# Reordering two hand-overs between stages and finishing two sample gates later, in a one-core decoder step

## The chip, the cores and the metric

The kernel runs on one core of one Trainium2 chip. The metric is the device time of one execution in microseconds. The kernel before takes 947.01 us, the median of three runs (946.09 to 949.28). Its five compute streams are TensorE (PE), VectorE (DVE), ScalarE (ACT), GpSimd (POOL) and SyncE (SP), which here only issues transfers. Each runs its own instructions in program order, and they meet at semaphores.

## The reference, cut to what matters

One inference step of a two-layer decoder, in float32, for 512 prompt rows and 8 sample rows (each with 1024 cached tokens in pages of 128). The width is 1024, heads have 64 columns.

```python
# layer 0: retention (8 heads) and stick-breaking attention (8 heads)
z = _rmsnorm(x, norm_g) @ w_in
rq, rk, rv, rg, sq, sk, sv, sg = jnp.split(z, 8, axis=-1)
o_ret = _head_groupnorm(o_ret, ret_gn_g)
# stick-breaking, per block of 128 queries
z = jnp.einsum('bqhd,bkhd->bhqk', qi, k) * d ** -0.5
lm = jnp.where(mask, jax.nn.log_sigmoid(-z), 0.0)
la = jax.nn.log_sigmoid(z) + lax.cumsum(lm, axis=3, reverse=True) - lm
a = jnp.where(mask, jnp.exp(la), 0.0)
mix = jnp.concatenate([o_ret * jax.nn.silu(rg), o_sb * jax.nn.silu(sg)], axis=-1)
x = x + mix @ w_out
# layer 1: sparse attention of three branches, mixed by sigmoid gates
z = _rmsnorm(x, norm_g) @ w_in
q, kc, vc, ks, vs, kw, vw, gate, bgate = _split_cols(z, IN1_SIZES)
gates = jax.nn.sigmoid(bgate)
y = x + (o * jax.nn.silu(gate)) @ w_out
```

## The kernel before, in words

The program is written by hand, engine by engine. The order of the work on each engine is the order of its code; nothing is scheduled by a tool. The 512 prompt rows are four tiles of 128 rows (`NT = 4`), and the 8 sample rows are a fifth row group, number `NT`, in `z`, the buffer of projected values. `ps` is PSUM, eight banks; `work`, `arena`, `wring`, `xres` are regions of SBUF that stages use in turn, `wring` for the weights that the SP queue streams in.

**Layer 0, projections.** `w_in` is done in chunks of 512 columns. The last one, `RG`, is the gate of retention; `SG` is the gate of the other branch. For each chunk TensorE does four tiles (`project_tile`, L750) and then the sample rows (`project_rows`, L759). ScalarE copies each result out of PSUM (L1369), with SiLU for the two gate chunks, and raises `bank_free`, which gives the bank back to TensorE. Since ScalarE holds one set of function tables at a time, SiLU and the exp/log functions need a table load between them (`ACT_TABLE_LOAD`); `preload_act_table_set` (L1385) asks for one ahead of its first use. During the tiles of `RG` TensorE also turns (transposes) the first pair of stick-breaking heads.

**First attention.** Stick-breaking runs in `SB_STEPS`, 16 steps `n`: four head pairs `i`, and four key blocks in each. A step passes through `front(n)` on TensorE (scores, L888), `tail_of(n)` on ScalarE (`softplus_tail`, L1336 to L1338: exp, log, and what goes with them), VectorE's softplus and masks, `tails(n)` on TensorE (the cumulative sums as matmuls with triangular constants, L898), `weights(n)` on ScalarE (exp, L1442), VectorE's mask, and `values(n)` on TensorE (L915); after the four blocks of a pair, VectorE's `mix` multiplies by the gate (L1801). `front(n+2)` stands at the end of step `n` and waits for the exp of step `n`, since it takes that step's banks. Between these pieces TensorE does the prompt's retention (`retention`, `ret_turn` L821, `ret_scores` L829), the next head pair's turning (`sb_turn`, copied by ScalarE, L1449) in steps with `j == 1`, and, in `sample_pages(n)`, four cached pages of the samples' stick-breaking (L926, which reads `zs`, the attention weights that ScalarE has made by an exp at L1453, mark `ds_a`). The samples' retention needs four products summed over partitions, `rs_sums` (L808); ScalarE copies the sums (L1409), transfers bring them back as rows (`rs_row`, `rs_back`), and VectorE ends the branch in `rows_center` and, at retention step 15, `rows_gate`: statistics, gain, times the gate `sec(NT, RG)` (L1768). The buffer of those rows is `B_rs`. The outputs of both branches are then projected by `w_out`.

**Layer 1.** Six column chunks `c` with four parts each, then the sample rows. The last chunk holds the last 256 columns of the output gate (SiLU) and the 48 columns of the branch gates `BG` (sigmoid). ScalarE evacuates at L1521 and, for the sample rows, L1529, where `parts` lists what function takes which columns and the last chunk takes them in reversed order. L1531 then preloads the exp table.

**Second attention.** `NUNIT = 64` units `n`: eight head pairs, in each four query tiles for the selected and four for the window branch. A unit goes through `scores` on TensorE (L1033), `row_max` on VectorE (L2021 causal mask, L2023 maxima), `exp` on ScalarE (L1546), `gate_weight` on VectorE (L2030 reciprocal, L2031 times the branch gate), `scale` on GpSimd (L689), `turn_p` on TensorE (L1184), `copy_p` on ScalarE (L1557) and `values` on TensorE. `exp` runs two units ahead, `copy_p` one behind. `cmp_scores` (L1204) and `cmp_weights` (L2047) are the compressed branch, once in eight units. The samples' attention is placed by tables of steps between the units; its values come in from unit 32 on (`VALUE_STEPS`), and VectorE ends them at L2098 and later lines.

`Marks` are counters on one semaphore per engine for steps of the samples' work (`sample_act` is ScalarE's). `st.done` makes VectorE wait for its own instruction before the next one.

## Time and profile before

| | |
|---|---|
| median of 3 runs (lowest to highest) | 947.01 us (946.09 to 949.28) |
| the profiled execution | 944.18 us |
| its span | 942.5 us |
| TensorE busy | 898.2 us (95%) |
| VectorE busy | 485.3 us (51%) |
| ScalarE busy | 292.7 us (31%) |
| GpSimd busy | 249.2 us (26%) |

The span is the time from the first to the last recorded instruction; the execution's own time is a little longer. In the chain of waits, which follows back from the last instruction what released what, TensorE holds 83% of the span, VectorE 6% and ScalarE 3%. A timeline lists an engine's work by start (us from the span's start), with duration, and in brackets the idle time just before it and whose work ended that idle time. A float32 matmul of the program stands as two records in the trace, so counts of TensorE rows are twice those of the code. The granted clock is a share of full speed (1.00 is 2.4 GHz, 0.50 is 1.2 GHz). The first gap below is the hand-over from the layer-0 projections to the first attention, about 250 to 269 us; the second is the one from the layer-1 projections to the second attention, about 655 to 662 us. Line numbers are those of the kernel before, unless said otherwise.

### The profile page before, as it was taken

What the parts mean: (1) busy time and instruction counts of PE and PEld (TensorE: products, weight loads), DVE (VectorE), ACT (ScalarE), POOL (GpSimd) and SP (SyncE); (2) the same over time, 40 slices, a digit from 0 to 9 for tenths busy, and PEclk for the clock granted to TensorE, in tenths of its full rate; (3) what the DMA queues carried; (4) which work ended last, traced back from release to release, by engine and by line L of the source; (5) the groups of instructions that cost most, each with busy time, mean ns of one, the idle gap of its engine ahead of it and who ended that gap; (6) DMA issues with size and microseconds to landing.
All of it is one profiled execution on the core that took longest, in us unless ns stands there. A gap on an engine that the chain in (4) does not pass through costs nothing.

```text
span 942.5 us, 15873 instructions
## 1 busy us (share of the span) xinstructions
PE 898.2 (95%) x5224; PEld 482.2 (51%) x5224; DVE 485.3 (51%) x965; ACT 292.7 (31%) x716; POOL 249.2 (26%) x353
## 2 busy tenths in 40 slices
PE   8999999999899999999999999998899998888998
PEld 5444444444456554454565676566545444444444
DVE  1147778779545653122233262724677776678211
ACT  6101111013365550032101110433565555655000
POOL 0000222310024430430424242000443346356000
PEclk9999999999999999999999999999899998999999
DMA  9333665684345467762414142030122134032211
GB/s 354 101 141 111 225 227 169 206 293 110 90 136 173 151 215 273 223 168 92 149 32 147 34 145 88 14 92 12 41 62 68 51 90 152 1 91 79 100 39 46
DMA packets 82487, 117.61 MB, mean 125 GB/s; under 512 B 21006, under 2 KB 45790, under 8 KB 82094
## 3 DMA queue, kind: packets, MB, share of 16 engines
q1 hardware_dynamic: 61824, 78.87, 25.4%
q0 software_dynamic: 10944, 29.41, 10.7%
q10 hardware_dynamic: 9648, 8.41, 2.8%
q8 instruction: 42, 0.69, 0.3%
q14 instruction: 29, 0.24, 0.1%
HBM read 108.70 MB, written 11.36 MB: 127 GB/s over the span
## 4 chain that ended last, share of the span: by engine, by line
PE 83%; DVE 6%; ACT 3%; issue 3%; DMA 2%; POOL 1%; SPq 1%; POOLq 1%; ACTq 0%; DVEq 0%
PE ps L750 26%; PE ps L1010 11%; PE ps L1016 6%; PE ps L1314 6%; PE ps L759 4%; PE ps L1033 4%; PE ps L1072 3%; PE ps L948 3%; PE ps L1184 3%; PE ps L1195 2%; DVE work L2023 2%; PE ps L1050 1%; PE ps L898 1%; PE ps L1227 1%; ACT z L1546 1%
## 5 line engine op out<-in xcount | busy, mean ns | idle before, releaser
L750 PE MATMUL ps<-wring,arena 128*128 128x512 f32 x448 | 195.3, 594 | 1.5 <-issue 1.5
L750 PEld LDWEIGHTS ps<-wring,arena 128*128 128x128 f32 x448 | 84.1, 190 | 103.9 <-issue 103.9
L689 POOL TENSOR_TENSOR z<-z,work 128x1024 f32<-128x1024 f32 (+1 forms) x64 | 80.1, 1254 | 154.1 <-DVE work L2031 153.3
L1010 PE MATMUL ps<-wring,z 128*128 128x512 f32 (+2 forms) x320 | 108.4, 494 | 0.0
L1546 ACT ACTIVATE z<-ps,work 128x512 f32<-128x512 f32 (+3 forms) x128 | 66.3, 524 | 72.4 <-DVE work L2023 69.4
L1369 ACT ACTIVATE z<-ps 128x512 f32<-128x512 f32 (+1 forms) x64 | 27.4, 433 | 181.8 <-PE ps L750 147.6
L1010 PEld LDWEIGHTS ps<-wring,z 128*128 128x128 f32 x320 | 55.4, 192 | 44.5 <-issue 42.9
L364 POOL DMA_DIRECT2D arena<-cache_sb_k x64 | 34.4, 537 | 161.7 <-DVE work L1666 137.7
L1871 DVE TENSOR_TENSOR arena<-ps,consts 128x512 f32<-128x512 f32 x32 | 30.4, 1024 | 84.0 <-PE ps L1050 84.0
L1828 DVE TENSOR_TENSOR xres<-xres,ps 128x512 f32<-128x512 f32 (+1 forms) x32 | 15.5, 485 | 86.5 <-PE ps L1314 38.9
L2023 DVE TENSOR_REDUCE work<-ps 128x1 f32<-128x512 f32 (+3 forms) x128 | 56.8, 486 | 2.2
L1033 PE MATMUL ps<-arena,wring 64*128 64x512 f32 (+3 forms) x256 | 53.2, 493 | 4.2 <-ACT z L1546 4.2
L1016 PE MATMUL ps<-z,wring 128*128 128x512 f32 x128 | 56.6, 595 | 0.0
L1314 PE MATMUL ps<-wring,z 128*128 128x512 f32 x128 | 55.5, 594 | 0.8 <-DVE z L2106 0.8
L1184 PE MATMUL ps<-consts,z 128*128 128x128 f32 x320 | 50.6, 290 | 4.9 <-ACT arena L1557 3.4
L1666 DVE TENSOR_TENSOR work<-arena 128x512 f32<-128x512 f32 x64 | 44.3, 692 | 20.7 <-DMA arena<-cache_sb_k 11.0
L1557 ACT ACTIVATE arena<-ps 128x512 f32<-128x512 f32 (+3 forms) x128 | 49.0, 439 | 16.8 <-PE ps L1184 16.8
L1184 PEld LDWEIGHTS ps<-consts,z 128*128 128x128 f32 x320 | 36.2, 145 | 33.9 <-issue 22.0
L1195 PE MATMUL ps<-arena,z 128*64 128x128 f32 (+3 forms) x256 | 49.3, 466 | 0.6 <-DVE z L2106 0.6
L1668 DVE TENSOR_REDUCE work<-work 128x512 f32 x64 | 43.9, 686 | 9.7 <-DVE work L1666 2.7
L2021 DVE TENSOR_TENSOR ps<-ps,consts 128x256 f32<-128x256 f32 x64 | 27.5, 430 | 36.9 <-PE ps L1033 36.7
L1314 PEld LDWEIGHTS ps<-wring,z 128*128 128x128 f32 x128 | 24.2, 190 | 31.5 <-issue 29.9
(325 smaller groups left out, 1263.4 us busy)
## 6 DMA issues: line engine op xcount, KB each, us to landing
wring<-w_in SPq DMA_DIRECT2D x12, 2048.0 KB, 10.6
arena<-cache_sb_k POOLq DMA_DIRECT2D x64, 256.0 KB, 3.0
arena<-cache_sb_v SPq DMA_DIRECT2D x64, 256.0 KB, 3.6
wring<-w_out SPq DMA_DIRECT2D x3, 2048.0 KB, 8.1
arena<-cache_sel_k SPq DMA_DIRECT2D x64, 64.0 KB, 1.8
consts<-aux SPq DMA_DIRECT2D x1, 2315.5 KB, 16.1
xres<-x_prompt SPq DMA_DIRECT2D x4, 512.0 KB, 9.5
wring<-w_in SPq DMA_DIRECT2D x2, 1024.0 KB, 8.5
```

The lines of the kernel that those rows point to most:

```text
L689: nc.gpsimd.tensor_tensor(P_u(n), P_u(n), bc(coef(n).unsqueeze(2), [P, 2, (NT - n % NT) * P]), ALU.mult).then_inc(n_scaled, 1)
L750: mm = pe.matmul(ps[:, t, 0:width], stat, mov, start=(k == 0), stop=(k == KT - 1))
L1010: mm = pe.matmul(ps[:, bank, at:at + w], normed1(k, t), wring[:, slot, k, lo:lo + w], start=(k == 0), stop=(k == KT - 1))
L1016: mm = pe.matmul(ps[:, bank, :], wring[:, slot, k, lo:lo + P], xn1[:, k // 2, k % 2, 0:SEQ], start=(k == 0), stop=(k == KT - 1))
L1033: mm = pe.matmul(ps[:, 2 * (n % 2) + u, 0:(t + 1) * P], qTs[halves(u), i % 2, t * P:(t + 1) * P], Kd[halves(u), br, i // 4, 0:(t + 1) * P] ...
L1184: mm = pe.transpose(ps[:, 4 + u, s * P:(s + 1) * P], P_u(n)[:, u, s * P:(s + 1) * P], ident)
L1195: mm = pe.matmul(ps[halves(u), 6, t * P:SEQ], z[:, t, col:col + DH], PT[:, br, u, PT_cols(t)], start=(n % 8 == 0), stop=(n % 8 == 7), skip ...
L1314: mm = pe.matmul(ps[:, t, :], gateT(k)[:, t * P:(t + 1) * P], wring[:, 1 - u, k, :], start=(k == 0), stop=(k == KT - 1))
L1546: nc.scalar.activation(P_u(n)[:, u], ps[:, 2 * (n % 2) + u, 0:(t + 1) * P], ACT.Exp, bias=nmax(n)[:, u:u + 1], accum_out=dens(n)[:, u:u + ...
L1557: nc.scalar.activation(arena[:, lo:lo + (t + 1) * 3 * P].rearrange("p (s x) -> p s x", x=3 * P)[:, :, 0:P], ps[:, 4 + u, 0:(t + 1) * P].re ...
L1666: TT(tmp.rearrange("p (a c) -> p a c", a=1), pages[:, u:u + 1, :], qbc[:, bass.ds(r // 2, 1), :], ALU.mult).then_inc(page_free, 1)
L2023: RED(nmax(n)[:, u:u + 1], ps[:, b + u, 0:(t + 1) * P], AX.X, ALU.max, negate=True).then_inc(n_max, 1)
```

## The change

On TensorE, `front(0)` moves ahead of the sample rows of chunk `RG`, and `rs_sums` from behind `tails(0)` to ahead of it, right behind `front(1)`. The waits for `zeroed` and `ds_a` move with the work that needs them, into `sample_pages(0)`. `front(0)` and `front(1)` wait for the two tiles whose banks they take instead of for all four.

On ScalarE, the preload of the exp/log table and the whole of `tail_of(0)` move ahead of the copies of the sample rows of `RG`. These copies would need the SiLU table, so they become plain copies, and the gate of the 8 sample rows is finished later: at retention step 14 ScalarE makes exp(-gate) of 8x512, and VectorE, in `rows_gate` at step 15, adds 1, takes the reciprocal and multiplies the gate by it. In the same way the samples' last 256 gate columns of layer 1 are copied plainly, ahead of the sigmoid; ScalarE makes exp(-gate) of 8x256 at unit 48 of the second attention, and VectorE adds, takes the reciprocal and multiplies at unit 52. The number of table loads in ScalarE's program falls from 17 to 16. GpSimd's and SP's orders are unchanged.

```diff
-        marks_act = Marks(sem("sample_act"), ["r_QT", "i_exp", "i_T", "sk_exp"])
+        marks_act = Marks(sem("sample_act"), ["r_QT", "i_exp", "i_T", "sk_exp", "g_exp"])
...
+        late_gate, late_exp = z[0:NB, NT, 5 * CH:BG], z[0:NB, NT, 0:BG - 5 * CH]
...
+        gate_exp = B_rs[0:NB, HW:2 * HW]
...
                     i, s = SB_STEPS[n]
                     lo, _ = sb_banks(n)
-                    pe.wait_ge(sb_a, n - 1) if n >= 2 else pe.wait_ge(bank_free, 5 + 5 * RG + NT)
+                    pe.wait_ge(sb_a, n - 1) if n >= 2 else pe.wait_ge(bank_free, 5 + 5 * RG + 2 + 2 * n)
                     pe.wait_ge(sb_T, 2 * i + 2)
                     for u in range(2):
                         mm = pe.matmul(ps[:, lo + u, 0:(NT - s) * P], kT_s(i, halves(u))[:, s * P:(s + 1) * P],
...
                 def sample_pages(n):
 
+                    if n == 0:
+                        pe.wait_ge(zeroed, 1)
+                        pe.wait_ge(ds_a, 1)
                     for j in range(4 * n, 4 * n + 4):
                         if j % NPG == 0:
                             pe.wait_ge(ds_om, j // NPG + 1)
...
                         ds_sums()
                         pe.wait_ge(bank_free, 5 + 5 * RG + 2)
                         sb_turn(0, 0)
+                front(0)
                 project_rows(RG, RG % 2, xnT_ready, 0)
-                front(0)
                 front(1)
-                pe.wait_ge(zeroed, 1)
-                pe.wait_ge(ds_a, 1)
+                rs_sums()
 
                 def out0_tile(t, ks):
...
                     i, j = n // NT, n % NT
                     turning = j == 1 and i + 1 < NHP
                     tails(n)
-                    if n == 0:
-                        rs_sums()
                     if turning:
                         pe.wait_ge(*((ret_T, 2), (ret_attm, 4), (ret_S, 4))[i])
                         sb_turn(i + 1, 4)
...
                 act.sem_inc(bank_free, 5)
                 norm_x(0)
 
+                def tail_of(n):
+
+                    i, s = SB_STEPS[n]
+                    lo, hi = sb_banks(n)
+                    dst = ln_s(n, s)
+                    act.wait_ge(sb_z, n + 1)
+                    act.wait_ge(sb_sp, n - 1) if n > 1 else None
+                    softplus_tail(ps[:, lo:hi, 0:(NT - s) * P], dst, sb_ln)
+
                 for n in range(NCHUNK0):
                     if n == 0:
                         act.wait_ge(xn_ready, 5)
                         act.wait_ge(xnT_ready, 5)
                     for t in range(NT + 1):
+                        if n == RG and t == NT:
+                            nc.scalar.preload_act_table_set(LOG_EXP)
+                            tail_of(0)
                         act.wait_ge(mm_done, 5 * n + t + 1)
                         for row, a, e in (quarters(0, CH) if t == NT else [(0, 0, CH)]):
                             ins_ = nc.scalar.activation(sec(t, n)[:, a:e], ps[row:row + rows[t], t, 0:e - a],
-                                                        ACT.Silu if n in (SG, RG) else ACT.Copy)
+                                                        ACT.Silu if n == SG or (n == RG and t < NT) else ACT.Copy)
                         ins_.then_inc(bank_free, 1)
                     if n in (SQ, SK):
                         act.wait_ge(ssq_ready, n + 1)
...
                         act.wait_ge(ds_scores, 1)
                         softplus_tail(zs, lnz, ds_ln)
 
-                nc.scalar.preload_act_table_set(LOG_EXP)
                 def ret_copies(t):
 
                     act.wait_ge(ret_turned, t + 1)
...
                     if n in (3 * NT + 1, 3 * NT + 2):
                         mix_copy(n - 3 * NT + 1)
                     if n == 3 * NT + 2:
+                        act.wait_ge(rs_back, 32)
+                        nc.scalar.activation(gate_exp, sec(NT, RG), ACT.Exp, scale=-1.0).then_inc(rs_row, 1)
                         act.wait_ge(gn_sum, NT + 1)
                         rsqrt(stats[0:NB, 40:48], DH, gn_rstd, NT + 1)
-
-                def tail_of(n):
-
-                    i, s = SB_STEPS[n]
-                    lo, hi = sb_banks(n)
-                    dst = ln_s(n, s)
-                    act.wait_ge(sb_z, n + 1)
-                    act.wait_ge(sb_sp, n - 1) if n > 1 else None
-                    softplus_tail(ps[:, lo:hi, 0:(NT - s) * P], dst, sb_ln)
 
                 def weights(n):
...
                     nc.scalar.activation(qT_s(i), ps[:, bank, :], ACT.Copy, scale=SCALE).then_inc(sb_T, 1)
                     nc.scalar.activation(kT_s(i), ps[:, bank + 1, :], ACT.Copy).then_inc(sb_T, 1)
 
-                tail_of(0)
                 act.wait_ge(ds_lasum, 1)
                 nc.scalar.activation(zs, zs, ACT.Exp).then_inc(ds_a, 1)
                 tail_of(1)
...
                         ins_.then_inc(bank_free, 1)
                         fetch(4 * c + t)
                     act.wait_ge(mm_done, 5 * n + NT + 1)
-                    for a, e, f in reversed(parts) if c == 5 else parts:
+                    for a, e, f in parts:
+                        f = ACT.Copy if c == 5 and f == ACT.Silu else f
                         for row, a2, e2 in quarters(a, e):
                             ins_ = nc.scalar.activation(z[0:NB, NT, c * CH + a2:c * CH + e2], ps[row:row + NB, NT, 0:e2 - a2], f)
                     ins_.then_inc(bank_free, 1)
...
                     if n == 43:
                         st.done(nc.scalar.activation(P_win, P_win, ACT.Exp, bias=stats[:, 9:10], accum_out=stats[:, 13:14]))
                         nc.scalar.activation(stats[:, 14:16], stats[:, 6:8], ACT.Exp).then_inc(*marks_act.next("sk_exp"))
+                    if n == 48:
+                        act.wait_ge(r_sent, 64)
+                        nc.scalar.activation(late_exp, late_gate, ACT.Exp, scale=-1.0).then_inc(*marks_act.next("g_exp"))
                     if n in VALUE_STEPS and VALUE_STEPS[n] + 3 < NB:
                         b = VALUE_STEPS[n] + 3
                         load_window("cache_win_v", b, vsets[b % 3][2], sv_used, b - 2, sv_loaded[b % 3])
...
                 def rows_gate():
 
                     o = B_rs[0:NB, 0:HW]
+                    dve.wait_ge(rs_row, 2)
+                    st.done(TS(gate_exp, gate_exp, 1.0, None, ALU.add))
+                    st.done(nc.vector.reciprocal(gate_exp, gate_exp))
+                    st.done(TT(sec(NT, RG), sec(NT, RG), gate_exp, ALU.mult))
                     dve.wait_ge(gn_rstd, NT + 1)
                     st.done(TT(heads(o), heads(o), bc(stats[0:NB, 40:48].unsqueeze(2), [NB, H, DH]), ALU.mult))
                     st.done(TT(o, o, cst("gain_ret", NB), ALU.mult))
...
                         sample_turn(PTURN_STEPS[n])
                     if n in VALUE_STEPS:
                         sample_values(VALUE_STEPS[n])
+                    if n == 52:
+                        dve.wait_ge(*marks_act.at("g_exp"))
+                        st.done(TS(late_exp, late_exp, 1.0, None, ALU.add))
+                        st.done(nc.vector.reciprocal(late_exp, late_exp))
+                        st.done(TT(late_gate, late_gate, late_exp, ALU.mult))
                     if i < 4:
                         for b, q in KEY_STEPS.get(j, [])[1:2]:
                             sample_keys(2 * i + b, q)
```

ScalarE at the first gap, before. The copies into `z` are those of chunk `RG` (128 rows a tile, 8 sample rows); `sb_z` counts fronts, `mm_done` projections, `ds_lasum` and `rs_sum` belong to the samples.

```order
L1369 ACTIVATE z<-ps 128x512 [waits mm_done] x4
L1369 ACTIVATE z<-ps 8x128 [waits mm_done]
L1369 ACTIVATE z<-ps 8x128 x3
L1385 ACT_TABLE_LOAD
L1336 ACTIVATE work<-ps 128x256 [waits sb_z]
L1337 ACTIVATE work<-work 128x256 [waits act_step]
L1338 ACTIVATE work<-work 128x256 [waits act_step]
L1453 ACTIVATE work<-work 128x512 [waits ds_lasum]
L1336 ACTIVATE work<-ps 128x512 [waits sb_z]
L1337 ACTIVATE work<-work 128x512 [waits act_step]
L1338 ACTIVATE work<-work 128x512 [waits act_step]
L1442 ACTIVATE wring<-ps 128x256 [waits sb_masked]
```

After (the same engine and place):

```order
L1384 ACTIVATE z<-ps 128x512 [waits mm_done] x4
L1380 ACT_TABLE_LOAD
L1339 ACTIVATE work<-ps 128x256 [waits sb_z]
L1340 ACTIVATE work<-work 128x256 [waits act_step]
L1341 ACTIVATE work<-work 128x256 [waits act_step]
L1384 ACTIVATE z<-ps 8x128 [waits mm_done]
L1384 ACTIVATE z<-ps 8x128 x3
L1459 ACTIVATE work<-work 128x512 [waits ds_lasum]
L1339 ACTIVATE work<-ps 128x512 [waits sb_z]
L1340 ACTIVATE work<-work 128x512 [waits act_step]
L1341 ACTIVATE work<-work 128x512 [waits act_step]
L1449 ACTIVATE wring<-ps 128x256 [waits sb_masked]
```

The table load and block 0's three instructions have moved ahead of the sample rows' four copies; everything else stands as it did.

TensorE at the same place, before (L759 the sample rows' projection, L888 `front`, L898 `tails`, L808 `rs_sums`, L821 the retention's turning):

```order
L759 MATMUL ps<-wring,arena 8x128 x31
L888 MATMUL ps<-xres 128x128 [waits sb_T,bank_free]
L888 MATMUL ps<-xres 128x128
L888 MATMUL ps<-xres 128x256 [waits sb_T,bank_free]
L888 MATMUL ps<-xres 128x256
L898 MATMUL ps<-xres,consts 128x128 [waits sb_sp,ds_a,zeroed]
L898 MATMUL ps<-xres,consts 128x128
L808 MATMUL ps<-arena,consts 2x512 [waits rs_t]
L808 MATMUL ps<-arena,consts 2x512 x3
L821 MATMUL ps<-consts,z 128x128 [waits bank_free,sections_ready]
L821 MATMUL ps<-consts,z 128x128 x7
L926 MATMUL ps<-arena,work 8x512 [waits vpage_loaded0,ds_om]
```

After (L891 is `front`, L762 the projection, L811 `rs_sums`, L901 `tails`, L932 `sample_pages`):

```order
L891 MATMUL ps<-xres 128x128 [waits sb_T,bank_free]
L891 MATMUL ps<-xres 128x128
L762 MATMUL ps<-wring,arena 8x128 [waits bank_free,xnT_ready]
L762 MATMUL ps<-wring,arena 8x128 x31
L891 MATMUL ps<-xres 128x256 [waits sb_T,bank_free]
L891 MATMUL ps<-xres 128x256
L811 MATMUL ps<-arena,consts 2x512 [waits rs_t]
L811 MATMUL ps<-arena,consts 2x512 x3
L901 MATMUL ps<-xres,consts 128x128 [waits sb_sp]
L901 MATMUL ps<-xres,consts 128x128
L824 MATMUL ps<-consts,z 128x128 [waits bank_free,sections_ready]
L824 MATMUL ps<-consts,z 128x128 x7
```

Block 0's scores stand ahead of the sample rows, the retention sums ahead of the first tails, and the wait for `ds_a` and `zeroed` has gone from `tails(0)` to the first page product.

ScalarE at the second gap, before (L1521 the last tile's branch gates, L1529 the sample rows):

```order
L1521 ACTIVATE z<-ps 128x2x48 [waits mm_done]
L1529 ACTIVATE z<-ps 8x48 [waits mm_done]
L1529 ACT_TABLE_LOAD
L1529 ACTIVATE z<-ps 8x128 x2
L1531 ACT_TABLE_LOAD
L1563 DMA arena<-cache_win_k 128x4x128 [waits cm_turned,kz_ready]
```

After:

```order
L1527 ACTIVATE z<-ps 128x2x48 [waits mm_done]
L1536 ACTIVATE z<-ps 8x128 [waits mm_done]
L1536 ACTIVATE z<-ps 8x128
L1536 ACTIVATE z<-ps 8x48
L1538 ACT_TABLE_LOAD
L1570 DMA arena<-cache_win_k 128x4x128 [waits cm_turned,kz_ready]
```

One load of two has gone, and the sigmoid has moved behind the copies.

VectorE at `n == 52` of the second attention, after (L2035 and L2037 are `row_max`, of units 54 and 55 here; L2044 and L2045 are `gate_weight`, of unit 53; L2148 to L2150 are new):

```order
L2037 TENSOR_REDUCE work<-ps 128x1 [waits dve_step]
L2037 TENSOR_REDUCE work<-ps 128x1
L2044 RECIPROCAL work<-work 128x2 [waits n_p]
L2045 TENSOR_TENSOR work<-work,z 128x2 [waits dve_step]
L2148 TENSOR_SCALAR z<-z 8x256 [waits sample_act]
L2149 RECIPROCAL z<-z 8x256 [waits dve_step]
L2150 TENSOR_TENSOR z<-z 8x256 [waits dve_step]
L2035 TENSOR_TENSOR ps<-ps,consts 128x2x128 [waits n_s,dve_step]
L2037 TENSOR_REDUCE work<-ps 128x1 [waits dve_step]
L2037 TENSOR_REDUCE work<-ps 128x1
```

The three new instructions stand between `gate_weight(53)` and `row_max(55)`, where in the order before the one follows the other directly.

## Rows read from the trace of the kernel before

**Rows 1.** Page, part 2: granted TensorE clock in 40 slices, in tenths.
```profile
PEclk9999999999999999999999999999899998999999
```

**Rows 2.** Timeline, ScalarE, first gap: start, us, work, count, [idle before, releaser].
```profile
251.19 0.60 ACT L1369 ACTIVATE z<-ps 128x512 f32<-128x512 f32 x1 [8.86 <-PE ps L750]
...
253.09 1.11 ACT L1369 ACTIVATE z<-ps 8x128 f32<-8x128 f32 x4 [1.30 <-PE ps L759]
...
254.21 1.28 ACT L1385 ACT_TABLE_LOAD   x1
...
260.29 2.39 ACT L1409 ACTIVATE arena<-ps 2x512 f32<-2x512 f32 x4 [0.87 <-PE ps L808]
...
264.02 0.81 ACT L1336 ACTIVATE work<-ps 128x768 f32<-128x768 f32 x1 [0.23 <-PE ps L888]
```

**Rows 3.** Timeline, TensorE, first gap.
```profile
252.95 0.93 PE L888 MATMUL ps<-xres 64*128 64x128 f32 x8
...
257.85 0.68 PE L898 MATMUL ps<-xres,consts 128*128 128x128 f32 x4 [3.97 <-DVE xres L1790]
...
258.46 1.79 PE L808 MATMUL ps<-arena,consts 128*2 128x512 f32 x8
...
268.09 1.16 PE L829 MATMUL ps<-wring 64*128 64x128 f32 x16 [0.40 <-ACT xres L1449]
```

**Rows 4.** Windows, TensorE: stretch, its us, busy us (count), clock, DMA share, GB/s.
```profile
258.00:260.00 2.00, 2.00 (x12) 0.66 0.04 8
...
260.00:262.00 2.00, 2.00 (x12) 0.50 0.00 0
...
780.00:790.00 10.00, 7.24 (x33) 0.71 0.83 269
...
800.00:806.00 6.00, 3.88 (x24) 1.00 0.00 1
```

**Rows 5.** Timeline, ScalarE and TensorE, second gap.
```profile
655.87 0.20 ACT L1529 ACTIVATE z<-ps 8x48 f32<-8x48 f32 x1 [4.06 <-PE ps L759]
...
656.08 1.28 ACT L1529 ACT_TABLE_LOAD   x1
...
657.94 1.28 ACT L1531 ACT_TABLE_LOAD   x1
...
660.83 0.71 PE L1033 MATMUL ps<-arena,wring 64*128 64x256 f32 x4 [4.17 <-ACT z L1546]
```

**Rows 6.** Timeline, TensorE: the same scores just behind the gap and one head later.
```profile
661.47 1.91 PE L1204 MATMUL ps<-arena,wring 128*128 128x32 f32 x8
...
689.14 1.08 PE L1204 MATMUL ps<-arena,wring 128*128 128x32 f32 x8
```

**Rows 7.** Source lines of VectorE: duration ns min/median/max, first and last start, forms.
```profile
L2030 DVE RECIPROCAL work<-work x64: 148/155/166, 660.7 to 870.9; 128x2 f32<-128x2 f32 x64
...
L2047 DVE RECIPROCAL work<-work x8: 203/203/204, 671.9 to 861.2; 128x8 f32<-128x8 f32 x8
...
L1669 DVE TENSOR_SCALAR work<-work x1: 427/427/427, 207.5 to 207.5; 128x512 f32<-128x512 f32 x1
```

**Rows 8.** Timeline, VectorE, at the end of the first attention.
```profile
357.33 0.68 DVE L1768 TENSOR_TENSOR z<-z,arena 8x512 f32<-8x512 f32 x1
...
366.63 0.69 DVE L1801 TENSOR_TENSOR z<-z,ps 128x512 f32<-128x512 f32 x1 [8.62 <-PE ps L915]
```

**Rows 9.** Timeline around unit 52 of the second attention.
```profile
839.64 0.43 DVE L2021 TENSOR_TENSOR ps<-ps,consts 128x256 f32<-128x256 f32 x1 [0.47 <-PE ps L1033]
...
840.07 3.33 POOL L689 TENSOR_TENSOR z<-z,work 128x1024 f32<-128x1024 f32 x2
...
840.70 2.73 DVE L2031 TENSOR_TENSOR work<-work,z 128x2 f32<-128x2 f32 x1
...
842.78 0.60 ACT L1557 ACTIVATE arena<-ps 128x512 f32<-128x512 f32 x1 [1.49 <-PE ps L1184]
...
847.80 0.43 DVE L2021 TENSOR_TENSOR ps<-ps,consts 128x256 f32<-128x256 f32 x1 [1.21 <-PE ps L1033]
```

## The prediction, made before the changed kernel ran

> **What bounds the kernel now.** TensorE is busy for almost the whole span and its granted clock is near full throughout, with two dips that show in the fortieths [rows 1]. So the end is set by TensorE nearly everywhere, and a change that takes no work from TensorE can gain only where TensorE stands still, or runs at the lower of its two clock levels. I read the chain of waits first (it runs on TensorE except at hand-overs), then the timelines of the two hand-overs between stages that the change touches, then the granted clock there.
>
> First gap, between the layer-0 projections and the first attention. TensorE ends the projections, computes both first score blocks, and then stands still for 3.97 us until VectorE has made the softplus of block 0 [rows 3]. What VectorE waits for is ScalarE: it copies the last 128-row tile at 251.19 to 251.79, waits 1.30 us for the eight sample rows, copies these, loads the exp/log table for 1.28 us, and only then starts block 0 [rows 2]. After that ScalarE stays the slow one. It idles another 0.87 us until TensorE's retention sums L808 are done, and 0.23 us for the third score block [rows 2]. TensorE gets the lead back at L829, which waits for ScalarE until 268.09 [rows 3].
>
> Second gap, from the layer-1 projections to the second attention. ScalarE gets the last sample rows at 655.87, takes a sigmoid, loads a table (1.28 us), does two SiLU pieces, loads the exp table (1.28 us), and starts the first exp. TensorE waits 4.17 us for it [rows 5].
>
> **The change, part by part.** *First gap.* In the order of ScalarE, table load and tail 0 now stand between the last tile and the sample rows. Between 251.79 and the third tail at 264.02 it has the same pieces as before, one table load included; what can go is its idle time there, 1.30 + 0.87 + 0.23 = 2.40 us [rows 2]. Does it all go? The 1.30: tail 0 needs front(0), which TensorE now issues right behind the last tile, and both fronts together take 0.93 us [rows 3], so it is done before the 1.28 us table load is. The sample rows are then finished long before ScalarE asks for them. The 0.87: the four L808 sums stand ahead of tails(0), directly behind front(1), so they are done before ScalarE reaches its copies of them. They took 1.79 us at the lower clock [rows 3], and they push tails(0) back to about the moment when VectorE delivers; nobody but ScalarE's exp of block 0 waits for that, and it has two other steps ahead of it. The 0.23: front(2) waits for that exp, which comes earlier. What is late next: ScalarE still, with no holes, and the turning of the second head pair now waits for ScalarE's copies. L829 then starts 2.4 us earlier, and what follows in the stage is tied to it by page buffers and semaphores. GpSimd waits for the sample rows' copies, which come about 1 us later than before, but its first product is used far later. Ends of this term: 0, if pages or another absolute time hold the stage, and 2.6 if the pieces also overlap a little better. I take 2.4.
>
> *Second gap.* The eight rows' gate is now copied raw, ahead of the sigmoid, so one load is gone. The row costs 1.28 us, and the next instruction begins 0.02 us behind it: 1.30 us [rows 5]. The first exp needs VectorE's maximum of unit 0, which is ready before. The page buffers and GpSimd's scaling follow exp. I take 1.30.
>
> The Trainium skill (ScalarE: Activation LUTs, What ACT_TABLE_LOAD costs) puts a switch of sets at 1.28 us for the load plus about 1.38 us for a drain. The rows here show the load and no drain behind it. By the page the gap would give 2.66 and the whole sum would be 1.36 us better.
>
> *The late retention gate, last step of the first attention.* ScalarE's exp of 8x512 stands ahead of its wait for the row statistics and costs nothing. VectorE gets an add, a reciprocal and a product of 8x512. The add is one 0.43 us row; the reciprocal is 155 ns for 2 columns and 203 for 8, so 8 ns a column, and an estimate for 512 is 4.2 us [rows 7]; the product is 0.68 [rows 8]. That is 5.3 us. VectorE's own work there ends at 358.01 and it then waits 8.62 us [rows 8]. Cover enough, 3.3 us to spare: 0. Without the cover every us beyond would hold mix(3).
>
> *The late layer-1 gate, unit 52 of the second attention.* ScalarE's exp at unit 48 stands where it waits for VectorE anyway: 0. VectorE gets the same three operations on 8x256: 0.2 to 0.4, then by the same slope 2.2, then 0.3 to 0.7 us [rows 7, 8]. They stand ahead of row_max of unit 55, which began at 839.64 [rows 9]. The product has two operands in SBUF, as L2031 has, and L2031 was held there until GpSimd's scaling ended, at 843.40 [rows 9]. So the product would end near 843.8 and row_max(55) come 4.2 us late. Who waits? ScalarE's exp(55), with the copy of unit 52 queued behind it (842.78, [rows 9]); that copy then ends about 2.7 us later, at 846.6. TensorE needs it for its next turn, which it reached about 846.2. VectorE had a hole of 1.21 us before 847.80 [rows 9], so it is level again two units later. Why so cheap: GpSimd's page issues held TensorE in these very units. Ends: 0 and 4.2; I take 0.2, since each step above has its own slack.
>
> *Clock.* After the first gap the granted clock was 0.66 and then 0.50 of full, 1.2 GHz [rows 4]. With no still stand left there TensorE has nothing to gain that ScalarE doesn't set. In the second gap the clock was low too: L1204 takes 1.91 us behind it and 1.08 one head later [rows 6]. The change shortens the still stand from 4.17 to 2.87 us. The rows give both answers: around 780 to 790, with 2.76 us of non-busy time, the clock fell (0.71); in 800 to 806, with 2.12 us, it didn't [rows 4]. 2.87 is nearer to the first, so I let it fall: 0. If it stays up, the least gain is L1204's 0.83 us, and the rest of the half-speed stretch, several us long, is partly hidden behind VectorE.
>
> **Sum.** 2.40 + 1.30 - 0.20 = 3.5 us. The profiled execution took 944.18 us, 1.7 more than its span; it would become 940.7. The median of the runs shown is 947.01, 2.83 above the profiled one, and I carry that over: 943.5. About 0.3%, 2.84 us, is what a measurement of this kernel can tell from no change, so the line for faster is 944.17.
>
> **Rivals.** *A: the clock stays up in the second gap.* For it: the still stand is 1.3 us shorter. Against: the fall around 784. It adds 0.83 or more: 942.6, or 941.3 if twice that comes through.
>
> *B: the first gap's gain is partly given back.* TensorE would now stand still twice within 5 us, about 1 us before the second turning and 1.7 us before L829, since ScalarE sets both. If that drops the clock for as long as in the old gap (0.66 over 2 us and 0.50 over 2, so 3.4 us at half speed, [rows 4]) just when TensorE takes the lead, it costs up to 1.7: 945.2. The same time results if a page load that doesn't move holds the stage.
>
> *C: slower, through VectorE's late gate.* The step holds VectorE in the middle of a stage where each unit goes TensorE, VectorE, ScalarE, GpSimd, TensorE. If the reciprocal costs more than 8 ns a column, or the slack of two units isn't there, the 4.2 us pass to TensorE whole: -2.4 - 1.3 + 4.2, so 947.5, slower than before by 0.5. It decides from about 2 us of hold beyond the slack; from 3.7 us on the change loses. Against it: the copy of unit 52 comes only about 0.4 us late by the rows.
>
> *D: the change doesn't do what it says.* A load could come back ahead of the sigmoid; in the order of instructions none does, so I give it nothing.
>
> **Chances.** Forecast 0.45, A 0.30, B 0.20, C 0.05. With about 1.2 us of spread between one measurement and the next, the forecast is under 944.17 in seven of ten, A in nine of ten, B in one of six, C never: 0.64 faster. Slower by 0.3% needs C and more, 0.03; same 0.33. The range takes A's better end and B's worse: 941.0 to 945.7.
>
> **What would show it.** Right: ScalarE's first softplus pieces begin about 253.1, no hole over 0.3 us before the third tail, L829's successor starts about 265.7, the first exp behind the second gap begins 3.7 us earlier than now, with one load in front of it, and the units 53 to 56 keep their spacing. Wrong: page waits of TensorE between 262 and 290; half clock in 260 to 270; a reciprocal of 8x256 far from 2.2 us with TensorE still behind it. Most would hang on the two stages running on unchanged behind their earlier start.

## The result and the profile after

The changed kernel takes 938.97 us, the median of 12 runs (937.25 to 940.01), beside 945.97 us (941.23 to 949.28, 12 runs, the three shown above among them) for the kernel before. The ratio is 0.9921, interval 0.9907 to 0.9934: about 7.5 us or 0.8% faster, twice the 3.5 us that were forecast, and below the stated range (941.0 to 945.7).

The profiled execution of the changed kernel took 939.90 us. So this pair of traces differs by 4.28 us only (944.18 before), and 4.27 us in the place of TensorE's last matmul. The executions of the kernel before lie 8 us apart, those of the changed one under 3. This difference between one pair of traces and the whole is the first thing to explain.

The page of the changed kernel: span, TensorE's busy time, and the granted clock in 40 slices, beside [rows 1].

```profile
span 938.2 us, 15882 instructions
...
PE 898.7 (96%) x5224; PEld 481.7 (51%) x5224; DVE 491.5 (52%) x971; ACT 291.8 (31%) x717; POOL 249.2 (27%) x353
...
PEclk9999999999999999999999999999799998999999
```

TensorE's busy time is half a us longer, and the time in which it was not busy fell from 44.3 to 39.5 us. The 40 slices show the same two dips of the clock, the one at the second gap deeper than before.

ScalarE's timeline at the first gap (start, us, work, count, [idle before, releaser]); it answers to [rows 2].

```profile
251.25 0.60 ACT L1384 ACTIVATE z<-ps 128x512 f32<-128x512 f32 x1 [8.86 <-PE ps L753]
...
251.87 1.28 ACT L1380 ACT_TABLE_LOAD   x1
...
253.16 0.38 ACT L1339 ACTIVATE work<-ps 128x256 f32<-128x256 f32 x1
...
258.08 2.37 ACT L1423 ACTIVATE arena<-ps 2x512 f32<-2x512 f32 x4
...
261.44 0.82 ACT L1339 ACTIVATE work<-ps 128x768 f32<-128x768 f32 x1
```

The table load now follows the last tile's copy at once (L1380), block 0 starts at 253.16 instead of about 255.5, and no wait stands in a bracket before the third tail at 261.44, which began at 264.02.

TensorE there, beside [rows 3]:

```profile
254.07 1.04 PE L811 MATMUL ps<-arena,consts 128*2 128x512 f32 x8
...
255.41 0.71 PE L901 MATMUL ps<-xres,consts 128*128 128x128 f32 x4 [0.31 <-DVE xres L1804]
...
261.61 1.09 PE L881 MATMUL ps<-consts,z 128*128 128x128 f32 x8 [0.89 <-ACT wring L1404]
...
265.52 1.16 PE L832 MATMUL ps<-wring 64*128 64x128 f32 x16 [1.48 <-ACT xres L1456]
```

The still stand ahead of the first tails is 0.31 us instead of 3.97. The sums L811 take 1.04 us instead of 1.79; the granted clock there is 1.00, as a table below shows. L832, the L829 of before, starts 2.57 us earlier.

The second gap, ScalarE and then TensorE, beside [rows 5] and [rows 6]:

```profile
653.38 0.48 ACT L1536 ACTIVATE z<-ps 8x128 f32<-8x128 f32 x2
...
653.88 1.28 ACT L1538 ACT_TABLE_LOAD   x1
...
655.17 0.69 ACT L1553 ACTIVATE z<-ps,work 128x512 f32<-128x512 f32 x1
```

```profile
656.76 0.70 PE L1036 MATMUL ps<-arena,wring 64*128 64x256 f32 x4 [2.88 <-ACT z L1553]
...
657.40 1.32 PE L1207 MATMUL ps<-arena,wring 128*128 128x32 f32 x8
```

One load is left, and exp follows 0.01 us behind it. TensorE stands still for 2.88 us instead of 4.17. The scores behind the gap take 1.32 us instead of 1.91 here, but the clock falls to half at 658.1 us, while they run.

VectorE's late gates, at the end of the first attention (beside [rows 8]) and at unit 52 (beside [rows 9]):

```profile
353.35 0.40 DVE L1776 TENSOR_SCALAR arena<-arena 8x512 f32<-8x512 f32 x1
...
353.79 3.34 DVE L1777 RECIPROCAL arena<-arena 8x512 f32<-8x512 f32 x1
...
357.16 0.68 DVE L1778 TENSOR_TENSOR z<-z,arena 8x512 f32<-8x512 f32 x1
...
363.85 0.69 DVE L1815 TENSOR_TENSOR z<-z,ps 128x512 f32<-128x512 f32 x1 [3.87 <-PE ps L918]
```

```profile
836.03 1.74 DVE L2149 RECIPROCAL z<-z 8x256 f32<-8x256 f32 x1
...
837.80 2.52 DVE L2150 TENSOR_TENSOR z<-z 8x256 f32<-8x256 f32 x1
...
840.36 0.43 DVE L2035 TENSOR_TENSOR ps<-ps,consts 128x256 f32<-128x256 f32 x1
```

The reciprocal of 8x512 takes 3.34 us, that of 8x256 1.74. The first gate leaves VectorE 3.87 us of idle time. The second holds it until `row_max(55)` at 840.36.

### The profile page after: what moved, and what is told of

Read it like the earlier page. It is cut to its first block, busy times and chain, and to the rows that moved or that the text cites. A ratio compares the mean times of both kernels' runs of the same rounds, so it can differ in the third digit from the quotient of the medians.

```text
span 938.2 us, 15882 instructions
## 1 busy us (share of the span) xinstructions
PE 898.7 (96%) x5224; PEld 481.7 (51%) x5224; DVE 491.5 (52%) x971; ACT 291.8 (31%) x717; POOL 249.2 (27%) x353
## 4 chain that ended last, share of the span: by engine, by line
PE 81%; DVE 7%; ACT 4%; issue 3%; DMA 2%; POOL 1%; SPq 1%; POOLq 1%; ACTq 0%; DVEq 0%
PE ps L753 27%; PE ps L1013 11%; PE ps L1019 6%; PE ps L1317 6%; PE ps L762 3%; PE ps L1036 3%; PE ps L1075 3%; PE ps L953 3%; PE ps L1187 2%; PE ps L1198 2%; DVE work L2037 2%; PE ps L1053 1%; PE ps L901 1%; DVE ps L2035 1%; PE ps L1230 1%
## 5 line engine op out<-in xcount | busy, mean ns | idle before, releaser
L2037 DVE TENSOR_REDUCE work<-ps 128x1 f32<-128x512 f32 (+3 forms) x128 | 56.8, 485 | 2.2
L1036 PE MATMUL ps<-arena,wring 64*128 64x512 f32 (+3 forms) x256 | 53.9, 499 | 2.9 <-ACT z L1553 2.9
L1676 DVE TENSOR_TENSOR work<-arena 128x512 f32<-128x512 f32 x64 | 44.3, 692 | 21.4 <-DMA arena<-cache_sb_k 11.2
L2035 DVE TENSOR_TENSOR ps<-ps,consts 128x256 f32<-128x256 f32 x64 | 27.5, 430 | 35.3 <-PE ps L1036 35.0
```

Of the source, the lines that this page charges most:

```text
L1036: mm = pe.matmul(ps[:, 2 * (n % 2) + u, 0:(t + 1) * P], qTs[halves(u), i % 2, t * P:(t + 1) * P], Kd[halves(u), br, i // 4, 0:(t + 1) * P] ...
L1676: TT(tmp.rearrange("p (a c) -> p a c", a=1), pages[:, u:u + 1, :], qbc[:, bass.ds(r // 2, 1), :], ALU.mult).then_inc(page_free, 1)
L2037: RED(nmax(n)[:, u:u + 1], ps[:, b + u, 0:(t + 1) * P], AX.X, ALU.max, negate=True).then_inc(n_max, 1)
```

## The experiments

In what follows "place" is the start of the same matmul in two traces, against the kernel before. "Lost clock" is the time times the share of the clock that wasn't granted: a stretch of 10 us at 0.83 has lost 1.7 us. A "still stand" is a time in which TensorE has nothing to do because it waits, and "half clock" is a granted clock of 0.50.

### The two parts alone, and both kernels again

`first_gap_only` has the layer-0 part of the diff, `second_gap_only` the layer-1 part (raw copies ahead of the sigmoid, late gate at unit 52); the other two are the kernels as they are.

> Only the layer-0 part of the change (first gap, late retention gate); the layer-1 part is as before. Theory 1, the medians differ by more than the traces because executions of the kernel before lose a varying time to the clock behind the first gap: 4 to 6 us faster than before, and its executions lie within about 3 us of each other, as those of the full change do (937.3 to 940.0). Theory 2, the extra comes from the second gap or from unit 52: 2.4 to 2.7 us faster, the size that the timelines show at the first gap (2.57), with a spread as wide as before's (941.2 to 949.3). Theory 3, the extra is chance of the kernel before's executions and belongs to no part: about 2.6 faster with a spread near before's.

> Only the layer-1 part of the change (second gap, late gate at unit 52). Theory 1: 1.3 us faster (one table load), spread as wide as before's, some 8 us. Theory 2: 4 to 5 us faster and a narrow spread. Theory 3: about 1.3 us faster, wide spread.

> The full change, on the same chip as its parts. All theories: 6 to 8 us faster than before (0.9921 measured). If the parts add, this is the sum of the two runs above; by theory 1 the first gap has all but 1.3 us of it.

> The kernel before, unchanged, for another trace of it and for what the measurement makes of no change. Ratio 1.000 within 0.2%. Theory 1: the execution's time against the earlier profile's 944.18 is explained by the time at half clock in 255 to 270 us of the span (3.4 us of it in the first profile). Theories 2 and 3: the difference lies elsewhere in the span.

Measured: the first part 0.9962 (0.9944 to 0.9979), the second 0.9952 (0.9935 to 0.9969), both 0.9913 (0.9896 to 0.9930), before again 0.9986 (0.9970 to 1.0002). In time 3.6, 4.5 and 8.2 us: the parts add. The second is worth more than the 1.3 us that the pair of traces showed at its gap (the interval is 2.9 to 6.1 us); the first, 3.6 beside 2.6, is not told apart from it (2.0 to 5.3). Theory 2 has the second part's size, the first part lies between theories 1 and 2, and no theory foresaw both. Their executions lie 7 and 4 us apart, so neither part alone is as narrow as the changed kernel (3 and 2 us).

The second trace of the kernel before shows where its executions differ. Clock of TensorE by stretches (stretch, its us, busy us and count, clock, DMA share, GB/s): the first gap in the earlier trace of the kernel before, then four stretches in its second trace, then the same four in the changed kernel.

```profile
254.00:264.00 10.00, 6.15 (x33) 0.83 0.01 2
```

```profile
254.00:264.00 10.00, 6.03 (x32) 0.66 0.07 25
430.00:442.00 12.00, 10.59 (x39) 1.00 0.31 118
655.00:671.00 16.00, 11.83 (x92) 0.68 0.09 25
776.00:796.00 20.00, 16.70 (x80) 0.83 0.70 220
```

```profile
254.00:264.00 10.00, 8.54 (x62) 1.00 0.36 118
430.00:442.00 12.00, 10.59 (x36) 0.86 0.00 0
655.00:671.00 16.00, 13.46 (x64) 0.68 0.15 43
776.00:796.00 20.00, 17.30 (x92) 0.83 0.48 158
```

In the first gap this execution of the kernel before was granted 0.66 over 10 us, a lost clock of 3.4 us; the earlier one 0.83, which is 1.7. TensorE's place moves back by 0.97 us more across the gap in the former. ScalarE's rows of the second trace say how:

```profile
261.36 2.39 ACT L1409 ACTIVATE arena<-ps 2x512 f32<-2x512 f32 x4 [0.99 <-PE ps L808]
...
265.43 0.81 ACT L1336 ACTIVATE work<-ps 128x768 f32<-128x768 f32 x1 [0.57 <-PE ps L888]
```

Its waits for TensorE are 0.99 and 0.57 us here instead of 0.87 and 0.23 [rows 2], and a third of 0.43 us, for VectorE, has come in ahead of them. Around 436 us one trace of before has a stretch at half clock and the other not, worth 1.70 us of place; around 646 us it is the other way round, 1.64 us. Of the 1.79 us by which this execution is longer, the first gap has 0.97, the start 0.44 and the second gap 0.58, and these two stretches nearly cancel: theory 1 has half of it. (The small rest is spread over other places.) Each kernel has such stretches, and they come and go from one execution to the next; in these traces each lost 1.71 us of clock, or twice or three times that (the last us of the span apart). The changed kernel has none in the first gap: none of the eight traces in which block 0's tail stands ahead of the sample rows has one there, and the four traces with the old order and an unfilled gap all do.

Over all executions, the mean granted clock tells the same. The kernel before had 0.986 (36 executions, 12.9 us lost), the first part alone 0.989 (10.5), the second alone 0.988 (11.2), the changed kernel 0.992 (18 executions, 7.7). Among the 36 executions of before, one us of lost clock goes with 0.75 us of span (correlation 0.88). By that slope the 5.2 us of lost clock that the change saves are worth 3.9 us, an estimate from a correlation, which leaves about 3 to 4.3 of the 7 to 8.2 us for everything else. The traces show where the 5.2 us can come from: the first gap lost 3.0 us on average in the four traces named and now loses none, the second gap 4.1 in five traces and 3.4 in five, and a stretch that begins between 641 and 653 us (see what stays open) cost 1.4 on average in six traces and none in eight.

### Filling the still stands

If the clock is what is gained, TensorE can be kept busy there instead, with nothing moved:

```diff
                 front(1)
+                for w in (512, 512, 512, 256):
+                    pe.matmul(ps[:, 5, 0:w], ident, qT_s(0)[:, 0:w], start=True, stop=True)
                 pe.wait_ge(zeroed, 1)
```

> The kernel before, with four matmuls without use (three of 512 columns, one of 256, into a free bank) put into TensorE's still stand of 3.97 us in the first gap; nothing is reordered. Theory clock (part of the first gap's gain is that TensorE no longer falls to half clock behind it): no stretch at half clock between 255 and 270 us; the retention sums there take 1.04 us instead of 1.79 to 1.88; L829, which starts 0.97 us later in the trace that lost 3.42 us of clock than in the one that lost 1.71, starts a further 0 to 0.9 us earlier; 0.5 to 1.5 us faster in all. Theory order (all of that gain is ScalarE's idle time): the stretch at half clock goes, L829 starts where it did, 0 us. If the stretch at half clock stays, the still stand is not what lets the clock fall.

TensorE and then ScalarE of that kernel:

```profile
253.78 3.27 PE L942 MATMUL ps<-xres,consts 128*128 128x512 f32 x8
...
257.82 0.68 PE L898 MATMUL ps<-xres,consts 128*128 128x128 f32 x4 [0.77 <-DVE xres L1792]
...
258.43 1.04 PE L808 MATMUL ps<-arena,consts 128*2 128x512 f32 x8
...
267.00 1.16 PE L829 MATMUL ps<-wring 64*128 64x128 f32 x16 [0.96 <-ACT xres L1451]
```

```profile
259.54 2.39 ACT L1411 ACTIVATE arena<-ps 2x512 f32<-2x512 f32 x4
...
262.92 0.82 ACT L1338 ACTIVATE work<-ps 128x768 f32<-128x768 f32 x1
```

The matmuls without use (L942) fill 3.27 of the 3.97 us. The sums L808 then take 1.04 us, no half clock is left between 254 and 264, ScalarE's waits of 0.87 and 0.23 us [rows 2] are gone without any change of order, and L829 starts at 267.00, 1.09 us earlier than in the profile before, a little more than the 0 to 0.9 expected. So the clock was part of the first gap, as the clock theory said. The whole kernel is not measurably faster, 0.9996 (0.9980 to 1.0012): in the profiled execution two stretches at half clock, at 811 and 824 us, take 2.87 us back. The place shows the effect; the time of the whole, at this size, does not.

The same in the changed kernel, in the second gap alone and in three still stands:

```diff
                 scores(1)
+                pe.wait_ge(*marks_dve.at("i_out"))
+                for w in (512, 512, 256):
+                    pe.matmul(ps[:, 5, 0:w], ident, qTs[:, 0, 0:w], start=True, stop=True)
                 pe.wait_ge(bank_free, 5 + 80)
...
                         turn_x(1, NT - 1)
+                        for _ in range(5):
+                            pe.matmul(ps[:, 5, 0:P], ident, ident, start=True, stop=True)
                         turn_x(1, NT)
...
                     take(7, nc_T, i + 1)
+                    for w in (512, 512, 256) if i == 4 else ():
+                        pe.matmul(ps[:, 7, 0:w], ident, qTs[:, 0, 0:w], start=True, stop=True)
                     pe.wait_ge(nc_p, 2 * i + 2)
```

> The changed kernel, with three matmuls without use (512, 512 and 256 columns) in TensorE's still stand of 2.88 us in the second gap. The traces of the changed kernel lose 5.12 and 1.71 us of clock behind that gap, and between 653 and 672 us they gain 0.61 and 2.00 us on the kernel before. Theory clock: no half clock between 655 and 670 us, and 1 to 2.5 us faster than the changed kernel (that is 8.5 to 10 us faster than before, ratio about 0.990). Theory order: as the changed kernel, 0.992.

> The changed kernel with matmuls without use in three still stands: the second gap as above, the one of 1.41 us around 431 us (five of 128 columns), and the one of 2.7 us around 778 us ahead of the turning of the compressed weights (512, 512, 256). Theory clock: the stretches at half clock behind all three go (431 to 440, 655 to 670, 780 to 790), and this is the fastest kernel of the four, 2 to 4 us faster than the changed one. Theory order: as the changed kernel.

With the second gap filled, no half clock is left behind it, and the place between 653 and 672 us gains 2.02 us; the changed kernel's two traces gained 0.61 (5.12 us lost there) and 2.00 (1.71 lost). The time is 0.9933 (0.9917 to 0.9950), not told apart from the changed kernel's own 0.9921 and 0.9913, which were measured in other sets of runs. The expected 1 to 2.5 us beyond it did not come: at this gap a trace that lost 1.71 us gains as much place as one that lost none, so only what is lost beyond that has a price (a gain of 0.98 us is left in the trace with 3.41 lost, 0.61 and 0.14 in those with 5.12). That VectorE covers it is argued, not tried.

With all three filled it is 935.33 us, 0.9903 (0.9887 to 0.9919); run again below, 934.69 and 0.9880 (0.9856 to 0.9904). Clock of the second of these two runs:

```profile
254.00:264.00 10.00, 8.53 (x64) 1.00 0.37 109
430.00:442.00 12.00, 11.71 (x49) 1.00 0.00 0
655.00:671.00 16.00, 12.34 (x86) 1.00 0.18 50
776.00:796.00 20.00, 17.57 (x104) 1.00 0.40 136
```

All four stretches are at full clock. The largest gain is at 778 us, where the changed kernel stands still for 2.70 us: with that filled, the place gains 2.9 to 3.2 us between 776 and 795 on the kernel before. This version is faster than both kernels. How much faster than the changed one is less sure, since that one was not measured beside it: by the ratios 1 to 4 us. `sums_behind` below, whose time and places are the changed kernel's, was run on the chip of the second run: 938.23 us (937.52 to 938.82) beside 934.69 (933.22 to 935.08), so 3.5 us.

Last, the kernel before with four still stands filled (these three, the second gap with 512, 512, 512 and 256 columns, and the first gap):

> The kernel before with matmuls without use in four still stands: the first gap (512, 512, 512, 256 columns), the one at 433 us (five of 128), the second gap (512, 512, 512, 256) and the one at 780 us (512, 512, 256). Nothing is reordered. Theory clock (more than half of the change's gain comes from clock that the kernel before loses behind its still stands): nearly no half clock left, and 5 to 7 us faster than before (executions lose 12.6 to 13.2 us of clock, at 0.75 us of time for each). What the change then still brings, against the next run, is the order alone: 3 to 4.5 us. Theory order: same as before within 1 us, the next run 7 us faster than this one.

> The changed kernel with the three filled still stands, again, on the chip of the run above. Both theories: 0.990 of before within 0.2%. Theory clock: 3 to 4.5 us less than the run above; theory order: about 7 less.

`before_filled` takes 940.43 us, 0.9935 (0.9910 to 0.9961), without a single instruction moved out of its order (two waits of TensorE moved with the fillings). The order theory, same as before within 1 us, falls. The other kernel is 5.7 us lower, more than the 3 to 4.5 expected, and `before_filled` still loses 4.7 us of clock on average and the other 0.9; that difference is worth 2.8 us by the slope above and leaves 2.9. Its trace has stretches at 643, 650 and 810 us, where nothing was filled, but also one at 663.7, behind the second gap: with 3.27 of its still stand filled and 0.97 left, the clock fell there all the same. So a filling does not always keep the clock up. By the places against `before_filled`, the order alone is worth 1.6 us in the first gap and 1.3 in the second; with 0.9 at unit 52 that is 3.8.

### The hold of VectorE at unit 52

Between 845 and 872 us the seven traces with the whole layer-1 part gain 0.9 us of place (0.88 to 0.93). The kernel before, with the same three VectorE instructions on dead data:

```diff
+                    if n == 52:
+                        dve.wait_ge(r_sent, 64)
+                        st.done(TS(late_exp, late_exp, 1.0, None, ALU.add))
+                        st.done(nc.vector.reciprocal(late_exp, late_exp))
+                        st.done(TT(late_exp, late_gate, late_exp, ALU.mult))
```

> The kernel before, with the three VectorE instructions of the late gate at unit 52 put in on dead data and nothing taken away (they leave no trace in the outputs). In the traces with the layer-1 part TensorE gains 0.90 to 0.96 us between 845 and 872 us. Theory held: the hold of VectorE itself makes that gain, since GpSimd then issues its page loads one behind the other; TensorE's place at 872 us against the kernel before is 0.9 earlier than at 845, the whole kernel about 0.9 us faster. Theory of the prediction (rival C or its own 0.2): the same place is 0 to 4.2 us later, the kernel that much slower. A third: 0, if that gain comes from the second gap's earlier start.

And the changed kernel without ScalarE's exp at unit 48 and VectorE's three instructions at unit 52, so that the samples' last 256 gate columns stay unfinished:

> The changed kernel without the late gate of unit 52 (the samples' last 256 gate columns stay unfinished; the load that it saves in the second gap stays saved). Theory held: the gain of 0.9 us between 845 and 872 us is gone, TensorE's place there moves with that at 845 within 0.1 us; the second gap keeps its gain of 1.30 us at L1036. Theory of the prediction: 0.2 us faster than the changed kernel, up to 4.2.

TensorE's waits there: the kernel before, then `held_vector`, then `gate_left_out` (the rows with the longer idle times).

```profile
854.03 0.86 PE L1261 MATMUL ps<-consts,wring 128*32 128x128 f32 x24 [1.52 <-issue]
...
863.78 0.63 PE L1213 MATMUL ps<-consts,wring 128*128 128x128 f32 x4 [0.97 <-DVE z L2101]
...
869.21 1.09 PE L1184 MATMUL ps<-consts,z 128*128 128x128 f32 x8 [1.42 <-POOL z L689]
```

```profile
857.60 1.09 PE L1184 MATMUL ps<-consts,z 128*128 128x128 f32 x8 [0.29 <-POOL z L689]
...
861.52 0.94 PE L1184 MATMUL ps<-consts,z 128*128 128x128 f32 x6 [0.77 <-ACT arena L1557]
...
866.04 0.63 PE L1213 MATMUL ps<-consts,wring 128*128 128x128 f32 x4 [0.35 <-DVE z L2101]
...
871.46 1.09 PE L1184 MATMUL ps<-consts,z 128*128 128x128 f32 x8 [1.41 <-POOL z L689]
```

```profile
850.00 0.86 PE L1264 MATMUL ps<-consts,wring 128*32 128x128 f32 x24 [1.52 <-issue]
...
859.75 0.63 PE L1216 MATMUL ps<-consts,wring 128*128 128x128 f32 x4 [0.97 <-DVE z L2112]
...
865.18 1.09 PE L1187 MATMUL ps<-consts,z 128*128 128x128 f32 x8 [1.43 <-POOL z L692]
```

In the kernel before TensorE waits 1.52 us at 854.03 and 0.97 at 863.78. With VectorE held for 4.5 us at unit 52, the 1.52 are gone, 0.29 and 0.77 come, and 0.97 shrinks to 0.35; the wait of 1.4 us behind them is in all three. The place moves from 3.16 us late at 845 to 2.26 late at 870. Without the late gate the old pattern is back, 1.52 and 0.97, and the place stays 4.03 us early. So the hold itself makes the gain: put in it comes, left out it goes. As a whole `held_vector` is 0.9994 (0.9974 to 1.0015) and `gate_left_out` 0.9939 (0.9916 to 0.9961), in which 0.9 us can't be told. Which load the 1.52 us wait for the rows do not say ("issue"), and that GpSimd then issues the four page loads around 857 us in 2.15 us rather than in 4.0 stands in the same traces, but may follow from it. That part of the theory stays open.

### The retention sums

```diff
                 front(1)
-                rs_sums()
...
                     tails(n)
+                    if n == 0:
+                        rs_sums()
```

> The changed kernel with the four retention sums back behind the first tails. The prediction puts 0.87 of the first gap's 2.40 us on their new place: L832, at 265.52 in the changed kernel, starts 0.9 us later, and ScalarE waits 0.6 to 0.9 us for the sums. Rival: ScalarE has other work in front of it by then, and nothing moves (0 to 0.2).

```profile
255.33 0.71 PE L901 MATMUL ps<-xres,consts 128*128 128x128 f32 x4 [1.28 <-DVE xres L1805]
...
255.97 1.04 PE L811 MATMUL ps<-arena,consts 128*2 128x512 f32 x8
...
265.46 1.16 PE L832 MATMUL ps<-wring 64*128 64x128 f32 x16 [1.48 <-ACT xres L1457]
```

L832 starts at 265.46, in the changed kernel at 265.52. The rival is right: while the clock is up, the new place of the sums is worth nothing. As a whole it is 0.9919 (0.9889 to 0.9950).

## Why the prediction was wrong, point by point

The step that failed is the *Clock* term. It was put at 0 for both gaps, from one execution, where the change saves 5.2 us of lost clock on average (12.9 before, 7.7 after); by the slope that is 3.9 us of the 7 to 8.2. The two terms of order at the gaps, 2.40 and 1.30 us, came out in size; that of unit 52 had the wrong sign and is 1.1 us of the rest.

**First gap, 2.40 us.** 2.57 in the pair of traces, so the size was right, but nearly half of it for a wrong reason. The 1.30 us of ScalarE's wait for the sample rows did go by the new order. The 0.87 were put on the sums' new place; `sums_behind` shows 0 for that at full clock, and `filled_first_gap` shows that 0.87 and 0.23 both go when the clock stays up. The rows said so: the sums "took 1.79 us at the lower clock".

**Clock behind the first gap, 0 us.** This failed most clearly: "TensorE has nothing to gain that ScalarE doesn't set." ScalarE was itself waiting for TensorE's slow sums. In the profile before this gap lost 1.71 us of clock, in the three other unfilled traces without the new order 3.41, which puts L829 another 0.57, 0.97 and 1.13 us later. The new order gains 2.6 us on the first of these traces and 3.3 on their average, near the 3.6 measured for the first part alone. One execution was taken for all of them. The Trainium skill (TensorE: Matmul & The Clock Gate, HAM oscillation — how this bites in real kernels) says of a loop of matmuls that the waits between its steps send TensorE back to its lower clock, and that restructuring the loop so that it does not wait there keeps the clock up. The traces agree at this gap: with the still stand of 3.97 us cut to 0.31 or filled, no half clock follows.

**Second gap, 1.30 us.** Right: L1036 starts 4.07 us earlier where 2.77 were gained before. The load with a drain behind it, which the Trainium skill puts at 2.66 us (ScalarE: Activation LUTs, What ACT_TABLE_LOAD costs), would have given 2.66; the still stand shrank by 1.29, and the rows show the next instruction 0.01 us behind the load. The measurement decides.

**Clock behind the second gap.** Taken as unchanged, and that it still falls is right: 5.12, 1.71, 3.42, 1.71 and 5.12 us lost in the five unfilled traces with one load less, against 3.42, 5.12, 5.12, 3.42 and 3.41 in the five with two loads and the gap unfilled. Rival A (it stays up) did not happen; a part of its gain did in those with 1.71. Its better end is a slip: twice 0.83 us gives 941.8, not 941.3, and the chances given add to 0.62 for faster, not 0.64.

**Late retention gate, 0 us.** Right. The reciprocal took 3.34 us where 4.2 were estimated, and 3.87 us of VectorE's wait are left.

**Late gate at unit 52, +0.2 us between 0 and 4.2.** Wrong in sign: -0.9. The chain of the prediction holds to the end: the product is held until GpSimd's scaling ends (2.52 us), and `row_max(55)` comes 4.1 us late. What was missing is an end below zero: behind the hold TensorE's waits fall otherwise, and one of 1.52 us is gone. (By the prediction's own rows the copy of unit 52 would have ended at 846.1, not 846.6.) Rival C named the right place and the wrong sign.

**Rival B.** TensorE does stand still twice behind the first gap, 0.89 and 1.48 us, as foreseen, and the clock stays at 1.00.

**From the trace to the median.** The sum of 3.5 us, against 4.27 in the pair, was then carried to the median with the 2.83 us by which the runs of before lay above their profile. This step cost 3.8 us: the changed kernel's median lies 0.93 us below its profiled execution, not 2.83 above. Of that, 1.04 us is the chance of three executions (over twelve the kernel before lies 1.79 above its profile); the other 2.7 go with the clock. The profiled execution of before had lost 10.2 us of clock where an average one loses 12.9; that of the changed kernel lost 10.4, with 7.7 on average. So one trace was luckier than its kernel and the other unluckier, and no offset can be carried from one kernel to another.

**What stays open.** Half clock that begins between 641 and 653 us showed in four of six traces without the layer-1 part and in none of eight with it, although that part changes no instruction ahead of it. So few traces may be chance. Of the 4.5 us of the layer-1 part alone, the places explain 2.2 and the clock lost less (11.2 instead of 12.9) 1.3; the last 1.0 lies inside the interval.

## What to carry to other kernels

Where TensorE stands still between stages, price the clock behind the stand too, and look at whom the slower matmuls then hold: the engine that seems to set the pace may be waiting for them. Before a trace's sum is carried to a median, compare the trace's clock with that of other executions. Matmuls without use in a still stand are a cheap test, and here also a gain: three fillings brought about 3.5 us on top of the change.

## What the runs showed of the hardware

Half clock followed the still stand of 2.70 us at 778 us in all eleven traces in which it was not filled, and none followed before 810 us in the three in which it was; the filling was worth 2.9 to 3.2 us of place. A stand of 1.41 us near 432 us was followed by half clock in five of eleven traces; stands of 0.89 and 1.48 us in the first attention of the changed kernel were not. A reciprocal on VectorE took 3.34 us for 8x512 and 1.74 for 8x256, so 6.3 ns for each further column. A product of two operands in SBUF, 8x256, took 2.52 us beside GpSimd's scaling, and one of twice the width 0.68 us without it.
